# One step of a hybrid decoder layer on one Trainium2 core: the last two experts' rows summed on TensorE, and attention loads reordered

## The chip, the cores and the metric

The kernel runs on one core of one Trainium2 chip. The metric is device time in microseconds of that core. The kernel before took 845.5 us (median of 3 runs, 844.31 to 845.64).

## The reference

One layer serves two groups of tokens with the same weights: a prompt of 256 tokens and 8 sequences of 8 sampled tokens each (64 rows), the latter with 256 cached tokens each. An mLSTM branch and a forgetting-attention branch ("FoX") run in parallel and are merged, then comes a mixture of experts with 32 gated MLPs, two of them per token:

```
proj = rmsnorm(x) @ w_in                     # mq mk mv mo, gates, fq fk fv, ga gb
logit[t,s] = q.k/sqrt(D) + F_t - F_s         # FoX, causal; keys, values, F also from the cache pages
merged = sigmoid(ga)*branch_a + sigmoid(gb)*branch_b
x = x + merged @ w_out
hg  = silu(t @ w_gate[e]) * (t @ w_up[e])
x  += sum over the token's two experts of gate * (hg @ w_down[e])     # top-1 group, top-2 in it
```

Besides y the step returns the new keys, values and forget gates and the mLSTM states.

## The kernel before, in words

All work is written out per engine, with semaphores by name. There are 48 dense chunks of 1024 x 256 weights (12 sections, `mo` to `out`, four chunks each), and a chunk is two or three *units* of matmuls on PE. ACT and DVE split each chunk into a high and a low part. A table made by `stages()` hangs smaller steps behind the units; every engine runs its share of a step in that order.

**Attention of the sampled rows.** FS0 to FS4 are its steps, for sequence b = 0 to 7. FS0 (DVE) lays out the queries and new keys; FS1 (PE, then softmax on DVE and ACT) the logits; FS2 the transposes of the probabilities; FS3 the product with the values: 24 small matmuls over the three blocks of 128 rows, two pages of the cache and the new rows in `fv`; FS4 the transpose of the result. FP1 to FP3 do the same for a prompt head. Turn n of the loop in `stages()` runs FS3 and FP3 of n-2, FS2 and FP2 of n-1, FS1 and FP1 of n and FS0 of n+1, behind the units of `fv`, chunk 3, and of `bm`. In FS3(0) PE first waits until all units of `fv` are evicted and DVE has added their low halves (`unit_free_a`, `low_added`). POOL's queue loads the keys (`keys(b)`, two DMAs of 512 KB, one per page) and the values (`values(b)`) in the order keys, values of b = 0, 1, 2, ..., and stores the new v (`out_v_prompt`, `out_v_sample`) ahead of keys(3). Keys have two buffers: b = 0 and the odd ones share one in `fm`; b = 2, 4, 6 use one in `em`, which is free once the matmuls that read the activations there are done. keys(b) waits for FS1(b-2), keys(1) for FS1(0), keys(2) for all units of `fv`; values(b) waits for FS3(b-2).

**Experts.** A one-hot matmul sorts the tokens by expert; an expert takes up to 64 rows (`CAP`). SP streams 96 weight blocks of 1 MB (gate, up and down of 32 experts) into 21 slots. Block number n waits for a counter of PE's progress, `e_used`: from n = 17 to 27 for the (n-16)th group of matmuls, later for the group 20 before it. For expert v PE runs gate and up (`start(v)`, L2178 and L2180), the transposes of h (`turn_h`, in the middle of `start(v+1)`, L2189) and the down projection (`down`, L2198); ACT does silu (L1125), DVE the product (L1718) and the copy of the transposes (`htp`, L1734). `take_y(v)` evicts the 64 x 1024 result into one of two row buffers `yrow`: ACT the left half (L1118), DVE the right half (L1713); from v = 2 on it first waits until the store from that buffer two experts earlier has landed (`e_y_stored0`, `e_y_stored1`). POOL scatters the rows to `y_rows` in DRAM by an indirect DMA (L756), with addresses from a table that DVE writes once (`row_words`, L1683, event `rows_ready`). `late_words` on DVE makes the gate weights.

**Tail.** When all scatters have landed, SP and ACT load `y_rows` back (`rows_of_y`, L468, L469), for tile t = 0, 1 (128 tokens each) and t = 2 (the sampled rows, as 128 half rows): one copy per choice k. `either` then reads a flag and branches: `crowd` is for experts with more than 64 tokens, else nothing is left to do. DVE multiplies and adds the six tiles to x (L1763), and SP stores y.

## Time and profile before

| what | value |
|---|---|
| median of 3 runs | 845.5 us (844.31 to 845.64) |
| profiled execution | 841.31 us, of which span 839.7 us |
| PE busy | 737.7 us, 88% |
| DVE, ACT, POOL busy | 403.3, 298.4, 140.2 us |
| DMA | 202.58 MB, mean 241 GB/s |
| mean granted clock of PE | 0.972 |

The span goes from the first to the last instruction; the execution has 1.6 us around it. Shares of busy time are means over stages with different limits: the dense part, the attention, and the experts.

### The profile page before, as it was taken

The page shows a single profiled execution, that of the slowest core. Times are in us where ns is not written, and L with a number is a line of the kernel's source. Part 1 is how long each engine was busy: PE and PEld are TensorE (multiplying, and loading weights), DVE is VectorE, ACT ScalarE, POOL GpSimd, SP SyncE. Part 2 cuts the span into 40 slices and gives each one's busy share as a digit, 9 for nine tenths or more (in the row PEclk, how much of TensorE's full clock was granted, in tenths as well). Part 3 has the DMA queues.
Part 4 walks back from the last instruction along what each step waited for, and adds up shares of the span by engine and source line. Part 5 has one row for each costly group of instructions (what it writes and reads, how often), then busy time and mean ns, then how long its engine had stood idle before and what let it go on. Part 6 is the DMA issues. An engine that isn't in the chain of part 4 may idle for free.

```text
span 839.7 us, 14577 instructions
## 1 busy us (share of the span) xinstructions
PE 737.7 (88%) x5478; PEld 589.1 (70%) x5478; DVE 403.3 (48%) x939; ACT 298.4 (36%) x550; POOL 140.2 (17%) x247
## 2 busy tenths in 40 slices
PE   2999899999999999988789999896899999778780
PEld 1799899998666698987677889884665555334440
DVE  3476233565755456584465657754842222111223
ACT  5532645374533455554122225445221111110110
POOL 5001000001343200322122101000012222212210
PEclk9999999999999999999999999997899999999996
DMA  5244433324888642725485536875599999999985
GB/s 191 101 151 140 149 126 126 101 101 172 253 247 249 206 151 101 265 103 192 135 290 183 169 140 259 348 303 197 199 414 417 420 418 417 421 418 419 418 340 199
DMA packets 38186, 202.58 MB, mean 241 GB/s; under 512 B 7442, under 2 KB 7970, under 8 KB 18914
## 3 DMA queue, kind: packets, MB, share of 16 engines
q1 hardware_dynamic: 23938, 158.98, 49.0%
q0 software_dynamic: 13744, 41.32, 15.7%
q10 hardware_dynamic: 432, 1.31, 0.4%
q8 instruction: 46, 0.75, 0.4%
q14 instruction: 26, 0.21, 0.1%
HBM read 184.24 MB, written 23.12 MB: 247 GB/s over the span
## 4 chain that ended last, share of the span: by engine, by line
PE 59%; DMA 17%; DVE 12%; ACT 5%; issue 5%; POOLq 0%; POOL 0%; SPq 0%; DVEq 0%; ACTq 0%
PE bank L1816 21%; DMA fm<-in_w_moe 10%; PE bank L1820 9%; PE bank L2178 7%; DMA em<-in_w_moe 3%; PE bank L1806 3%; PE bank L2198 3%; DVE rm L1167 3%; PE bank L1978 2%; ACT rm L824 2%; PE bank L2062 2%; PE bank L1967 1%; PE bank L2150 1%; DMA fm<-in_cache_kT 1%; DMA fm<-y_rows 1%
## 5 line engine op out<-in xcount | busy, mean ns | idle before, releaser
L1816 PE MATMUL bank<-rm 128*128 128x320 f32 x1344 | 206.0, 311 | 2.6 <-ACT fm L852 1.6
L1816 PEld LDWEIGHTS bank<-rm 128*128 128x128 f32 x1344 | 197.4, 188 | 7.0 <-issue 3.1
L1167 DVE TENSOR_TENSOR rm<-fm,rm 128x2048 fp32r<-128x2048 f32 x48 | 110.0, 2292 | 71.8 <-ACT rm L824 71.2
L1820 PE MATMUL bank<-rm 128*128 128x256 f32 x960 | 120.8, 284 | 2.4 <-DVE fm L1558 2.4
L1820 PEld LDWEIGHTS bank<-rm 128*128 128x128 f32 x960 | 116.9, 191 | 3.3 <-issue 2.9
L2178 PE MATMUL bank<-fm,em 128*64 128x256 f32 x368 | 92.6, 397 | 18.1 <-DMA fm<-in_w_moe 12.8
L824 ACT ACTIVATE rm<-fm 128x2048 fp32r<-128x2048 f32 x48 | 91.9, 1915 | 17.0 <-PE bank L1816 11.1
L2178 PEld LDWEIGHTS bank<-fm,em 128*64 128x64 f32 x368 | 49.2, 141 | 53.8 <-issue 31.5
L2180 PE MATMUL bank<-fm,em 128*64 128x256 f32 x320 | 81.4, 401 | 0.0
L1125 ACT ACTIVATE fm<-bank 64x256 f32<-64x256 f32 x32 | 12.0, 376 | 137.6 <-PE bank L2180 137.6
L756 POOL DMA_INDIRECT y_rows<-fm,im x32 | 28.9, 903 | 166.7 <-DVE fm L1713 166.7
L2180 PE MATMUL bank<-em 128*64 128x256 f32 x192 | 46.3, 384 | 0.0
L684 POOL DMA_DIRECT2D fm<-in_state_C x32 | 17.6, 550 | 164.4 <-DVE fm L1320 119.2
L2180 PEld LDWEIGHTS bank<-fm,em 128*64 128x64 f32 x320 | 43.0, 142 | 0.0
L1806 PE MATMUL bank<-rm 128*128 128x256 f32 x320 | 42.9, 286 | 0.0
L1399 DVE SCALAR_TENSOR_TENSOR fm<-fm,bank 128x257 f32<-128x257 f32 x64 | 28.0, 479 | 30.4 <-PE bank L1978 29.5
L1718 DVE TENSOR_TENSOR fm<-bank,fm 64x256 f32<-64x256 f32 x32 | 13.6, 426 | 60.2 <-ACT fm L1125 60.1
L1734 DVE COPY fm<-bank 128x128 f32<-128x128 f32 x32 | 9.3, 291 | 66.4 <-PE bank L2189 66.3
L1806 PEld LDWEIGHTS bank<-rm 128*128 128x128 f32 x320 | 40.0, 191 | 1.6 <-DVE fm L1558 1.0
L2178 PE MATMUL bank<-em 128*64 128x256 f32 x144 | 34.6, 383 | 4.3 <-DMA em<-in_w_moe 4.3
L2198 PE MATMUL bank<-em,fm 128*64 128x512 f32 x144 | 34.1, 593 | 1.5 <-issue 0.9
L1713 DVE COPY fm<-bank 64x512 f32<-64x512 f32 x32 | 22.2, 694 | 26.9 <-PE bank L2198 26.9
(399 smaller groups left out, 989.4 us busy)
## 6 DMA issues: line engine op xcount, KB each, us to landing
fm<-in_w_moe SPq DMA_DIRECT2D x57, 1024.0 KB, 25.7
fm<-in_w_dense SPq DMA_DIRECT2D x48, 1024.0 KB, 4.9
em<-in_w_moe SPq DMA_DIRECT2D x39, 1024.0 KB, 27.1
fm<-in_state_C POOLq DMA_DIRECT2D x32, 257.0 KB, 5.2
out_C_sample<-fm POOLq DMA_DIRECT2D x32, 257.0 KB, 6.4
fm<-in_cache_v POOLq DMA_DIRECT2D x16, 512.0 KB, 4.5
fm<-in_cache_kT POOLq DMA_DIRECT2D x10, 512.0 KB, 5.7
em<-in_cache_kT POOLq DMA_DIRECT2D x6, 512.0 KB, 8.2
```

What stands on the lines that cost most here:

```text
L684: pool.dma_start(Cin[n % NCIN], A["state_C"][n % BS, n // BS]).then_inc(sem(f"cin_in{n % NCIN}"), 16)
L756: pool.indirect_dma_start(y_rows, bass.IndirectOffsetOnAxis(ap=row_i[:, v:v + 1].bitcast(U32), axis=0), yrow[v % NY], None, bounds_check=6 ...
L824: s(A_(pair[c % 2][0], cube(raw[c % RAW1], KC), ACT.Copy), sem("hi_done"))
L1167: s(TT(pair[c % 2][1], cube(raw[c % RAW1], KC), pair[c % 2][0], ALU.subtract), sem("split_done"))
L1399: done(STT(Cout[n % NCOUT][:, k, :], Cin[n % NCIN][:, k, :], dec8[:, HM * b + h:HM * b + h + 1], bank[bk][:, 0:DE], ALU.mult, ALU.add), bk)
L1713: CP(yrow[v % NY][:, D // 2:D], bank[4 + v % 2][CAP:2 * CAP, :]).then_inc(sem("e_y_right"), 1)
L1806: ins = mm(bank[b][:, 0:CW], samp[:, k, :], w[:, k, :], start=(k == 0 and i == 0), stop=(k == KC - 1 and i == 1))
L1816: ins = mm(bank[b][:, 0:NT], w[:, k, P * u:P * (u + 1)], a[:, k, :], start=first, stop=final)
L1820: ins = mm(bank[b][0:r, 0:CW], a[:, k, TILE0[u]:TILE0[u] + r], w[:, k, :], start=first, stop=final)
L2178: last_g = mm(bank[b][0:CAP, 0:FE], x[:, k, :], g[:, k, :], start=(k == 0), stop=(k == KC - 1), skip_group_check=True)
L2180: last_u = mm(bank[b][CAP:2 * CAP, 0:FE], x[:, k, :], u[:, k, :], start=(k == 0), stop=(k == KC - 1), skip_group_check=True)
L2198: ins = mm(bank[b][CAP * j:CAP * (j + 1), :], hT[:, k, :], w[:, k, 512 * j:512 * (j + 1)], start=(k == 0), stop=(k == 1), skip_group_check ...
```

## The change

It has two parts.

*Attention.* FS0(0) comes one unit earlier. keys(2) waits for one unit less (the last unit of `fv` reads its activations from elsewhere). On POOL's queue keys(b+2) now follow values(b), and keys(2) and keys(3) come right behind values(1). FS3 goes over the three blocks of rows in its outer loop, and the wait for `fv` stands only before the third.

*Experts 30 and 31.* Their rows are no longer scattered and loaded back. POOL clears `yrow` and scatters zero rows to their places first (`rows_out(30)`, `rows_out(31)`, ahead of expert 0's), so each buffer's counter is one store ahead, and `take_y(0)` and `take_y(1)` now wait for a store as well. Their results go to `y_last` in SBUF. DVE makes a 128 x 128 matrix of gate weights by lane for each of the two experts and each tile (`share_rows`, 18 instructions), PE transposes the six and DVE copies them (`take_shares`). At the end PE multiplies these with `y_last`, ten matmuls of 512 columns into five banks, and DVE adds the banks to x (`add_last`). SP and ACT load `y_rows` once expert 29's store has landed; ACT issues its loads ahead of its last eviction. DVE's additions now lie inside `calm`, behind the branch of `either`.

```diff
@@ -114,7 +114,7 @@
-    after("fv", 2, 2).append(("FS0", 0, 0))
+    after("fv", 2, 1).append(("FS0", 0, 0))
     for n in range(HF + 2):
@@ -368,6 +368,13 @@
         crowd_h = im[:, 8:10]
+        last_ranks = cube(fm[:, base_masks + 1434:base_masks + 1440], 2)
+        last_shares = fm[:, base_masks + 1440:base_masks + 1452].rearrange("p (k t e) -> p k t e", k=2, t=3)
+        shares = [cube(slot[0][:, 384 * i:384 * (i + 1)], 3) for i in range(2)]
+        shares_T = [slot[0][:, 768 + 384 * i:768 + 384 * (i + 1)] for i in range(2)]
+        lanes, other_share = slot[0][:, 1536:1536 + P], slot[0][:, 1664:1664 + P]
+        y_last = [slot[1][:, 512 * i:512 * (i + 1)] for i in range(2)]
+        sum_banks = ((0, 2), (6, 7), (4,))
@@ -657,7 +664,7 @@
                 if b == 2:
-                    pool.wait_ge(sem("unit_full"), units(first("bm"))[0])
+                    pool.wait_ge(sem("unit_full"), units(first("bm"))[0] - 1)
                 elif b:
@@ -709,15 +716,20 @@
             values(0)
-            for b in range(1, BS):
+            keys(1)
+            values(1)
+            keys(2)
+            keys(3)
+            for b in range(2, BS):
                 if b == 3:
...
                     out(O["v_sample"], fv[0:NS, 2, :], "v_stored")
-                keys(b)
                 values(b)
+                if b + 2 < BS:
+                    keys(b + 2)
@@ -743,6 +755,12 @@
+            def rows_out(v):
+
+                pool.indirect_dma_start(y_rows, bass.IndirectOffsetOnAxis(ap=row_i[:, v:v + 1].bitcast(U32), axis=0),
+                                        yrow[v % NY], None, bounds_check=6 * P - 1, oob_is_err=False)\
+                    .then_inc(sem(f"e_y_stored{v % NY}"), 16)
+
@@ -751,11 +769,20 @@
                         pool.wait_ge(sem("rows_ready"), 1)
+                        for w in (NE - 2, NE - 1):
+                            rows_out(w)
+                    if v == NE - 4:
+
+                        pool.wait_ge(sem("e_used"), unit(NE - 5, 1) + 1)
+                        nc.gpsimd.memset(shares_T[0], 0.0)
+                        nc.gpsimd.memset(shares_T[1], 0.0)
+                        nc.gpsimd.iota(lanes, pattern=[[0, 2], [1, CAP]], base=0, channel_multiplier=0,
+                                       allow_small_or_imprecise_dtypes=True).then_inc(sem("iota_ready"), 1)
+                    if v >= NE - 2:
+                        continue
                     pool.wait_ge(sem("e_y_left"), v + 1)
                     pool.wait_ge(sem("e_y_right"), v + 1)
-                    pool.indirect_dma_start(y_rows, bass.IndirectOffsetOnAxis(ap=row_i[:, v:v + 1].bitcast(U32), axis=0),
-                                            yrow[v % NY], None, bounds_check=6 * P - 1, oob_is_err=False)\
-                        .then_inc(sem(f"e_y_stored{v % NY}"), 16)
+                    rows_out(v)
                 for u in range(NY):
@@ -771,6 +798,7 @@
             pool.wait_ge(sem("xs_ready"), 1)
+            g(nc.gpsimd.memset(y_area, 0.0))
             run_experts()
@@ -1113,9 +1141,10 @@
                 act.wait_ge(sem("e_used"), unit(v, 2) + 1)
-                if v >= NY:
-                    act.wait_ge(sem(f"e_y_stored{v % NY}"), 16 * (v // NY))
-                A_(yrow[v % NY][:, 0:D // 2], bank[4 + v % 2][0:CAP, :], ACT.Copy).then_inc(sem("e_y_left"), 1)
+                if v < NE - 2:
+                    act.wait_ge(sem(f"e_y_stored{v % NY}"), 16 * (v // NY + 1))
+                left = yrow[v % NY][:, 0:D // 2] if v < NE - 2 else y_last[v % 2][0:CAP, :]
+                A_(left, bank[4 + v % 2][0:CAP, :], ACT.Copy).then_inc(sem("e_y_left"), 1)
@@ -1127,10 +1156,10 @@
                     sorted_more((4 * (v - 2), 4 * (v - 2) + 2))
-            take_y(NE - 1)
             for u in range(NY):
...
             rows_of_y(act, 1)
+            take_y(NE - 1)
@@ -1695,6 +1724,10 @@
                 s(TSC(pairs[0:NS, 2:4], crowd3[0:NS, 2, :], row_no[0:NS, :], None, ALU.subtract), sem("chosen"))
+                for k in range(2):
+                    s(CP(last_ranks[:, k, :], scal[3 * k]))
+                    s(TT(last_shares[:, k, :, :], hot[k][:, :, NE - 2:NE], wts[:, :, k:k + 1].broadcast_to([P, 3, 2]),
+                         ALU.mult))
                 s(CP(flag_i, most[0:1, 0:1]))
@@ -1705,12 +1738,35 @@
+            def share_rows():
+
+                dve.wait_ge(sem("iota_ready"), 2)
+                for i in range(2):
+                    for t in range(3):
+                        r = ROWS[t]
+                        for k, out in enumerate((shares[i][0:r, t, :], other_share[0:r, :])):
+                            s(TSC(out, lanes[0:r, :], last_ranks[0:r, k, t:t + 1], last_shares[0:r, k, t, i:i + 1],
+                                  ALU.is_equal, ALU.mult))
+                        s(TT(shares[i][0:r, t, :], shares[i][0:r, t, :], other_share[0:r, :], ALU.add),
+                          sem("chosen") if (i, t) == (1, 2) else None)
+
+            def take_shares():
+
+                dve.wait_ge(sem("router_full"), 8)
+                for i in range(2):
+                    s(CP(shares_T[i][:, 0:2 * P], bank[6 + i][:, 0:2 * P]))
+                    sides = shares_T[i][:, 2 * P:3 * P].rearrange("p (r h) -> p r h", h=2)
+                    for h in range(2):
+                        rows = slice(CAP * h, CAP * (h + 1))
+                        s(CP(sides[rows, :, h], bank[6 + i][rows, 2 * P:2 * P + NS]), sem("chosen") if i + h == 2 else None)
+
...
                 dve.wait_ge(sem("e_used"), unit(v, 2) + 1)
-                if v >= NY:
-                    dve.wait_ge(sem(f"e_y_stored{v % NY}"), 16 * (v // NY))
-                CP(yrow[v % NY][:, D // 2:D], bank[4 + v % 2][CAP:2 * CAP, :]).then_inc(sem("e_y_right"), 1)
+                if v < NE - 2:
+                    dve.wait_ge(sem(f"e_y_stored{v % NY}"), 16 * (v // NY + 1))
+                right = yrow[v % NY][:, D // 2:D] if v < NE - 2 else y_last[v % 2][CAP:2 * CAP, :]
+                CP(right, bank[4 + v % 2][CAP:2 * CAP, :]).then_inc(sem("e_y_right"), 1)
@@ -1734,6 +1790,10 @@
                     half_words()
+                if e == NE - 4:
+                    share_rows()
+                if e == NE - 2:
+                    take_shares()
                 if e == 1:
@@ -1751,17 +1811,38 @@
-
-            either(dve, crowd, dve.nop)
+                add_rows((0, 1, 2))
+
+            def add_rows(ts, final=True):
+
+                for t in ts:
+                    n = D if t < 2 else D // 2
+                    dve.wait_ge(sem(f"rows_of_y{t}"), 32)
+                    for k in range(2):
+                        w = wts[:, t, k:k + 1] if t < 2 else by_half[:, k:k + 1]
+                        s(STT(xe[:, t, 0:n], gat[2 * t + k][:, 0:n], w, xe[:, t, 0:n], ALU.mult, ALU.add),
+                          sem("y_done") if k and final else None)
+
+            def add_last(t):
+
+                dve.wait_ge(sem("router_full"), 9 + t)
+                for j, b in enumerate(sum_banks[t]):
+                    w = slice(512 * j, 512 * (j + 1))
+                    s(TT(xe[:, t, w], xe[:, t, w], bank[b][:, :], ALU.add),
+                      sem("y_done") if j + 1 == len(sum_banks[t]) else None)
             dve.wait_ge(sem("xe_in"), 16 * 2)
-            for t in range(3):
-                n = D if t < 2 else D // 2
-                dve.wait_ge(sem(f"rows_of_y{t}"), 32)
-                for k in range(2):
-                    w = wts[:, t, k:k + 1] if t < 2 else by_half[:, k:k + 1]
-                    s(STT(xe[:, t, 0:n], gat[2 * t + k][:, 0:n], w, xe[:, t, 0:n], ALU.mult, ALU.add),
-                      sem("y_done") if k else None)
+            counted = dict(s.seen)
+
+            def calm():
+                s.seen = dict(counted)
+                add_rows((0, 1), False)
+                add_last(0)
+                add_last(1)
+                add_rows((2,), False)
+                add_last(2)
+
+            either(dve, crowd, calm)
@@ -2047,15 +2128,15 @@
                 b = st[1]
-                if b == 0:
-
-                    pe.wait_ge(sem("unit_free_a"), units(first("fv") + CPS)[0] - n_low(first("fv") + CPS))
-                    pe.wait_ge(sem("low_added"), n_low(first("fv") + CPS))
                 pe.wait_ge(sem("fs_pt"), b + 1)
...
                 claim(st, 4)
-                for h in range(HF // 2):
-                    for j in range(3):
+                for j in range(3):
+                    if b == 0 and j == 2:
+
+                        pe.wait_ge(sem("unit_free_a"), units(first("fv") + CPS)[0] - n_low(first("fv") + CPS))
+                        pe.wait_ge(sem("low_added"), n_low(first("fv") + CPS))
+                    for h in range(HF // 2):
                         for i in range(2):
@@ -2240,10 +2321,32 @@
                         .then_inc(sem("router_full"), 1)
+                if v == NE - 3:
+                    pe.wait_ge(sem("chosen"), 4)
+                    for i in range(2):
+                        for t in range(3):
+                            r = ROWS[t]
+                            ins = nc.tensor.transpose(bank[6 + i][:, P * t:P * t + r], shares[i][0:r, t, :], ident[0:r, 0:r])
+                    ins.then_inc(sem("router_full"), 1)
                 if v == 0:
...
+
+            pe.wait_ge(sem("chosen"), 5)
+            for i in range(2):
+                pe.wait_ge(sem("e_y_left"), NE - 1 + i)
+                pe.wait_ge(sem("e_y_right"), NE - 1 + i)
+                for t in range(3):
+                    w = shares_T[i][:, P * t:P * (t + 1)]
+                    if t < 2:
+                        for h in range(2):
+                            rows = slice(CAP * h, CAP * (h + 1))
+                            ins = mm(bank[sum_banks[t][h]][:, :], w[rows, :], y_last[i][rows, :], start=(i == 0), stop=(i == 1))
+                    else:
+                        ins = mm(bank[sum_banks[t][0]][:, :], w, y_last[i], start=(i == 0), stop=(i == 1))
+                    if i == 1:
+                        ins.then_inc(sem("router_full"), 1)
```

Three places in the order of the instructions show it. The first is on PE, FS3(0) (`fm 32x128`, 24 matmuls) behind the last unit of `fv` (`rm 128x256`), up to FS2(1) (`fm 128x64`) and FS1(2) (`32x264`). Before:

```order
L1806 MATMUL bank<-rm 128x256
L2062 MATMUL bank<-fm 32x128 [waits values_in0,fs_pt,bank_free4,low_added,unit_free_a]
L2062 MATMUL bank<-fm 32x128 x23
L2044 MATMUL bank<-fm 128x64 [waits bank_free5,fs_prob]
L2044 MATMUL bank<-fm 128x64
L2044 MATMUL bank<-fm 64x64
```

and now:

```order
L1887 MATMUL bank<-rm 128x256
L2143 MATMUL bank<-fm 32x128 [waits bank_free4,values_in0,fs_pt]
L2143 MATMUL bank<-fm 32x128 x15
L2143 MATMUL bank<-fm 32x128 [waits low_added,unit_free_a]
L2143 MATMUL bank<-fm 32x128 x7
L2125 MATMUL bank<-fm 128x64 [waits bank_free5,fs_prob]
L2125 MATMUL bank<-fm 128x64
```

Sixteen of the 24 no longer stand behind the wait for `fv`. The second is on POOL, from the packing of expert 2's tokens (`COPY em<-fm`) to the first scatter. Before:

```order
L738 TENSOR_LOAD im
L738 ISA x2
L744 ISA [waits e_used]
L744 COPY em<-fm 128x512
L756 DMA y_rows<-fm,im 768x1024 [waits e_y_right,e_y_left,rows_ready]
```

and now:

```order
L750 TENSOR_LOAD im
L750 ISA x2
L756 ISA [waits e_used]
L756 COPY em<-fm 128x512
L760 DMA y_rows<-fm,im 768x1024 [waits rows_ready]
L760 DMA y_rows<-fm,im 768x1024
L760 DMA y_rows<-fm,im 768x1024 [waits e_y_right,e_y_left]
```

Two scatters stand ahead of expert 0's, and they wait for the table alone. The third is on DVE, from `row_words` over the eviction of expert 0 to the start of `late_words`. Before:

```order
L1718 TENSOR_TENSOR fm<-bank,fm 64x256 [waits e_silu]
L1683 TENSOR_SCALAR im<-bank 64x32 [waits router_full]
L1713 COPY fm<-bank 64x512 [waits e_used,rows_ready]
L1734 COPY fm<-bank 128x128 [waits e_hT_full]
L1688 TENSOR_REDUCE em<-em 128x3 [waits router_exps]
```

and now:

```order
L1774 TENSOR_TENSOR fm<-bank,fm 64x256 [waits e_silu]
L1712 TENSOR_SCALAR im<-bank 64x32 [waits router_full]
L1769 COPY fm<-bank 64x512 [waits e_y_stored0,e_used,rows_ready]
L1790 COPY fm<-bank 128x128 [waits e_hT_full]
L1717 TENSOR_REDUCE em<-em 128x3 [waits router_exps]
```

The eviction has a third wait, for the store of zero rows.

## Rows read from the trace of the kernel before

**Rows 1.** The page: the span, and GB/s in 40 equal slices of it.
```profile
span 839.7 us, 14577 instructions
...
GB/s 191 101 151 140 149 126 126 101 101 172 253 247 249 206 151 101 265 103 192 135 290 183 169 140 259 348 303 197 199 414 417 420 418 417 421 418 419 418 340 199
```

**Rows 2.** Timeline of PE (start us, us, line, count [idle <-releaser]), attention.
```profile
385.12 1.98 PE L2027 MATMUL bank<-fm 128*32 128x264 f32 x16 [1.76 <-DVE fm L1466]
...
409.84 4.48 PE L2062 MATMUL bank<-fm 128*32 128x128 f32 x48 [4.52 <-DVE fm L1529]
...
414.57 1.97 PE L2027 MATMUL bank<-em,fm 128*32 128x264 f32 x16
...
423.81 2.81 PE L2062 MATMUL bank<-fm 128*32 128x128 f32 x48
...
429.60 1.98 PE L2027 MATMUL bank<-fm 128*32 128x264 f32 x16 [2.65 <-DMA fm<-in_cache_kT]
...
454.19 1.98 PE L2027 MATMUL bank<-fm 128*32 128x264 f32 x16
...
458.94 0.52 PE L2008 MATMUL bank<-fm 128*128 128x128 f32 x3 [1.23 <-DVE fm L1493]
...
468.02 1.97 PE L2027 MATMUL bank<-em,fm 128*32 128x264 f32 x16
```

**Rows 3.** Timeline of DVE in the attention: bank 4's copy, fv's last addition.
```profile
405.26 0.28 DVE L1438 COPY fm<-bank 128x128 f32<-128x128 f32 x1
...
409.32 0.41 DVE L1529 TENSOR_TENSOR fm<-bank,fm 64x256 f32<-64x256 f32 x1
```

**Rows 4.** Timeline of POOL in the attention: keys(3).
```profile
419.99 1.82 POOL L664 DMA_DIRECT2D fm<-in_cache_kT  x2 [1.67 <-issue]
```

**Rows 5.** Timeline of DVE at the start of the experts.
```profile
612.91 0.18 DVE L1683 TENSOR_SCALAR im<-bank 64x32 int32<-64x32 f32 x1 [2.64 <-PE bank L2218]
613.13 0.69 DVE L1713 COPY fm<-bank 64x512 f32<-64x512 f32 x1
615.05 0.29 DVE L1734 COPY fm<-bank 128x128 f32<-128x128 f32 x1 [1.23 <-PE bank L2189]
```

**Rows 6.** Tile y_rows from 600 to 760 us: the scatters.
```profile
L756 POOL DMA_INDIRECT y_rows<-fm,im x23: 899/899/994, 614.8 to 755.4; - x23
...
DMA to landing us min/median/max: 6.2/6.5/7.6
```

**Rows 7.** Tile y_rows, the last scatter alone.
```profile
L756 POOL DMA_INDIRECT y_rows<-fm,im x1: 899/899/899, 821.2 to 821.2; - x1
DMA to landing us min/median/max: 2.6/2.6/2.6
```

**Rows 8.** Timeline of PE: the down projection of expert 1.
```profile
616.72 1.89 PE L2198 MATMUL bank<-fm 128*64 128x512 f32 x8
```

**Rows 9.** Tile in_w_moe: the load issued at 625.9 us.
```profile
DMA to landing us min/median/max: 6.1/6.1/6.1
```

**Rows 10.** Tile in_w_moe: the load issued at 605.5 us, behind idle DMA engines.
```profile
DMA to landing us min/median/max: 4.8/4.8/4.8
```

**Rows 11.** Tile y_rows: the scatter of expert 29, issued at 812.0 us.
```profile
DMA to landing us min/median/max: 6.4/6.4/6.4
```

**Rows 12.** Timeline of the tail.
```profile
819.68 0.69 DVE L1713 COPY fm<-bank 64x512 f32<-64x512 f32 x1 [2.08 <-PE bank L2198]
...
823.83 0.80 SPq L468 DMA_DIRECT2D fm<-y_rows  x2
...
828.80 2.60 DVE L1763 SCALAR_TENSOR_TENSOR em<-fm,em 128x1024 f32<-128x1024 f32 x2 [8.43 <-DMA fm<-y_rows]
...
832.77 4.18 DVE L1763 SCALAR_TENSOR_TENSOR em<-fm,em 128x1024 f32<-128x1024 f32 x4 [1.36 <-DMA fm<-y_rows]
```

**Rows 13.** Groups by line: an addition with one operand in PSUM.
```profile
L1534 DVE TENSOR_TENSOR fm<-bank,fm 128x320 f32<-128x320 f32 x1 | 0.5, 492 | 0.0
```

**Rows 14.** Timeline of PE: two matmuls on the two halves of the rows.
```profile
278.16 1.00 PE L1978 MATMUL bank<-fm 64*128 64x257 f32 x4
```

## The prediction

> **What bounds the kernel now.** I read the page's head first, then the timeline of PE, and only where PE stands idle the timelines of the engine that it waits for. The span is 839.7 us, and the GB/s line shows two regimes [rows 1]: up to the 29th slice (some 609 us) the DMA engines are rarely full and the order of PE, DVE and ACT sets the pace; from there to the 38th slice they move 414 to 421 GB/s without a pause. That is the stream of expert weights. So a microsecond saved before 609 us reaches the end only if the stream starts earlier by as much; one lost at its start is lost for good; and behind the last weight there is a tail.
>
> **Attention.** PE stands idle three times that the change touches [rows 2]. It waits 1.76 us for FS0(0), which DVE runs behind the low half of fv; 4.52 us before FS3(0), which waits for DVE's last addition of fv at 409.32 [rows 3]; and 2.65 us before FS1(3) at 429.60 for the keys of sequence 3, which POOL issued only at 419.99, behind values(2) and the output of v [rows 2 to 4].
>
> - FS0(0) one unit earlier: DVE has its copies done before PE ends unit (fv,2,2), so FS1(0) follows at once. Gain 1.76 us, and DVE's chain behind it moves with it: the bank-4 copy of 405.26 to 403.5, the last fv addition of 409.32 to 407.56 [rows 3].
> - FS3(0), page rows first: it starts when bank 4 is free, some 0.7 us after the shifted copy starts (404.2). Two thirds of its usual 2.81 us [rows 2] end at 406.1, before the addition ends (409.32 - 1.76 + 0.41 = 407.97). The last third, 0.94 us, runs from 408.0. FS2(1)'s transposes take 0.3, so FS1(2) starts at 409.3 where it started at 414.57 [rows 2]: gain 5.3, the 1.76 included. At the pace of before's FS3(0), 4.48 us for the whole [rows 2], the last third takes 1.5 and the gain is 4.7; if DVE's chain does not move with FS0(0) either, it is 4.7 - 1.76 = 2.9.
> - keys(3) is now issued after FS1(1), some 18 us earlier than 419.99, so the 2.65 us go. Not all is gained: DVE, which splits a dense chunk in this turn, is late next. The same turn without a key wait took 468.02 - 454.19 = 13.83 us and has a wait of 1.23 for DVE at 458.94; this one took 429.60 - 414.57 = 15.03 [rows 2]. Gain 1.2 (bounds 0 and 2.65).
> - The other moves on POOL's queue (keys(4) to keys(7) ahead of the values) cost nothing: the two DMAs of a pair take 1.82 us to issue [rows 4], and no later turn waits for keys or values.
>
> Sum for the attention: **-6.5 us**, bounds -2.9 and -7.95 (5.3 + 2.65). Up to the experts everything is ordered by PE, DVE and ACT, so this carries.
>
> **Start of the experts.** Here the change adds a wait. Two scatters of zero rows are issued first, and they cannot start before the row table (rows_ready, DVE at 612.91 + 0.18); take_y(0) on DVE and ACT now waits until the first has landed. POOL starts a scatter 1.0 us after the event (the first at 614.8, DVE's copy ended at 613.13 + 0.69) [rows 5, 6]: 614.05. The 23 scatters of 600 to 760 us landed 6.2 to 7.6 us after their start, with weights beside them; the last of all, with nothing beside it, after 2.6 [rows 6, 7]. I take the median 6.5: 620.55, where DVE copied at 613.13. Behind the blocked copy stands htp(1) on DVE, 615.05 [rows 5]; it now ends at 620.55 + 0.69 + 0.29 + gaps = 621.6, and down(1) on PE, at 616.72 [rows 8], starts there: 4.9 us late. PE idles those 4.9 us; after the idle 4.52 us of 409.84, FS3 took 4.48 us instead of 2.81 [rows 2], so I add 1.67. The load that waits for the next expert's matmuls was issued at 625.9 and landed 6.1 us later [rows 9]; in an empty queue a load lands after 4.8 [rows 10], so it had 1.3 us to spare. 4.9 + 1.7 - 1.3 = **+5.3 us**, lost from a stream that is full from there on [rows 1]. Bounds: +0.8 (landing after 2.6 us; the two longer steps in DVE's late_words still shift PE by some 2.1) and +6.4 (7.6 us).
>
> By the Trainium skill (DMA: Bandwidth & Descriptors, Anatomy of one DMA) a DMA from POOL takes about 2.0 us plus its bytes at 436 GB/s; that is an estimate of 2.6 us for 256 KB, which the row of the last scatter agrees with and the 23 others do not, and the sum by it is that of the first rival.
>
> The memset of y_area on POOL delays packed(1), which PE needs only a whole expert later: 0. share_rows (18 DVE instructions), take_shares (6) and POOL's two memsets and iota stand where DVE and POOL wait for PE, which waits for weights: 0. Without that cover DVE's 24, at most 0.29 us each by the 128x128 copy [rows 5], would cost up to 7 us.
>
> **The tail.** The rows are fetched after the store of expert 29, issued at 812.01 and landed 6.4 us later, at 818.4 [rows 11]; before, after the last one, at 823.83 [rows 12]. DVE began its first tile 5.0 us after that issue (828.80) and its second 8.9 us after (832.77) [rows 12]. So now 823.4 and 827.3. Six transposes in front of the last expert delay PE by some 0.7 us, hidden by that wait. The two additions of tile 1 take 2 x 1.31 (the 2.60 of tile 0's pair), and tile 2's two take 1.56 (4.18 - 2.62) [rows 12]. New are five additions of 128x512 from PSUM: 0.49 for 320 columns [rows 13] and 0.69 for a 512-column copy [rows 12] bound them; I take 0.72 with the step's gap. 827.3 + 2.6 + 1.45 + 1.45 + 1.55 + 0.72 = 835.1, where DVE ended at 832.77 + 4.18 = 836.95. **-1.85 us**; bounds -2.9 (0.5 each) and -0.6 (the store lands after 7.6 us). PE's ten one-hot matmuls come right behind the last down projection (820.3): the nearest are two matmuls on 64-row halves, four records of 257 columns in 1.00 us [rows 14], so one of 512 columns takes about 1.0 us and the ten 10. PE has tile 0 at 827.4 and tile 1 at 829.4, DVE wants them at 829.9 and 831.4: cost 0, with 2 us to spare.
>
> **Sum**: -6.5 + 5.3 - 1.85 = -3.05 us. The profiled execution took 841.31 us (span 839.7), so 838.3; the median of the three runs is 845.5, 4.2 us above it, so the forecast is **842.5 us**.
>
> **The rivals.**
> 1. *The zero rows land quickly.* At 614 us the queue of weights is short; if the scatter lands after 2.6 us, the loss is 0.8: -6.5 + 0.8 - 1.85 = -7.5, **838.0 us**. For it: the last scatter's row [rows 7]. Against: not one of 23 in the stage below 6.2 [rows 6]. 15%.
> 2. *DVE's branch comes into the open* (slower). The branch that chooses the crowd or the calm way stood in DVE's idle 8.43 us ahead of the first addition [rows 12]; now the adds wait for it right behind the last eviction, which ends at 821.1 (819.68 + 0.69 + 0.7). With the second tile's rows at 827.3 it costs nothing up to some 3.6 us; each microsecond beyond counts fully. If it fills the whole 8.43 us, the adds start at 829.5 and need 10.4 us: 839.9 instead of 836.95, so -6.5 + 5.3 + 2.95 = +1.75, **847.3 us**. For it: no row shows its price. Against: it is one register load and a jump. The Trainium skill (Runtime: NRT & Kernel Launch, Instruction fetch mechanics) has a rule for it: a taken branch to code that is not at hand has to fetch that code by DMA before the engine goes on; the calm code now lies behind the crowd loop. No run here shows it yet. 12%.
> 3. *Half of the attention's gain stays away*: FS3(0) keeps its slow clock, and the key wait moves to DVE altogether, the lower bound: -2.9 + 5.3 - 1.85 = +0.55, **846.1 us**, no difference. For it: DVE and ACT form the chain between 388 and 409 us. Against: everything in that chain moves with FS0(0). 18%.
>
> **How the numbers follow.** The forecast has 48%, the three rivals 15, 12 and 18, and 7% are left for what I don't see. What can be told from no change is 0.2%, 1.7 us. The forecast's own range is 840 to 845 (its bounds, not all at once), and some four fifths of it is faster by more than 1.7 us. Faster: 0.39 + 0.15 + 0.03 from the third rival + 0.02 = 0.59; slower: 0.12 + 0.04 + 0.02 = 0.18; the rest, 0.23, the same. The range goes from the first rival to the second, 838 to 847.5; beyond it lie about 2 in 10.
>
> **What the changed profile would show.** Attention right: no idle time ahead of FS1(0) and FS1(3), FS3(0) with its wait in its last third, and the last FS4 some 6.5 us earlier. Start of the experts right: a wait of DVE and ACT for y_rows of 7 us at the first eviction, PE idle 4 to 5 us ahead of down(1), and a hole of some 5 us in the GB/s near 630 us. Were there no hole, the first rival holds. Tail right: y_rows loads at about 5 us ahead of the last eviction's old place, DVE's first add within 3 us of its last eviction, and 3.6 us of new additions; a gap of over 4 us between eviction and first add, with the rows long landed, is the second rival. A time above 847.5 or below 838 would make the working wrong, not only a size.

## The result and the profile after

The changed kernel takes **836.26 us** (median of four runs, 835.94 to 838.31) against 844.9 for the kernel before in the same comparison: ratio 0.9906, 95% interval [0.9883, 0.9929], so some 8 us faster, where 842.5 (838.0 to 847.5) was forecast. (A gain in us is here always the median of before times the ratio's distance from 1.) A second comparison gave 838.05 against 844.31, ratio 0.992 [0.9901, 0.9939]. Against the profile of before ([rows 1]) the profiled span is only 4.7 us shorter; the end of the experiments shows part of the reason, and part stays open.

In the rows PE is TensorE (PEld its weight loads), DVE VectorE, ACT ScalarE, POOL GpSimd, and SPq the queue on which SyncE issues the weight loads.

**The page.** Span and GB/s in 40 slices of the changed kernel, as in [rows 1].

```profile
span 835.0 us, 14670 instructions
...
GB/s 193 102 152 153 138 133 120 102 102 171 253 249 252 201 159 102 227 115 224 237 244 245 125 80 322 353 228 214 268 302 391 419 418 419 418 419 419 418 397 222
```

The weight stream fills earlier (268 in the 29th slice instead of 199), but the 30th and 31st slices show 302 and 391 where 414 and 417 stood: the stream has a hole.

**The attention, timeline of PE** (start us, us, line, count, idle before and its releaser), answering [rows 2].

```profile
383.13 1.98 PE L2108 MATMUL bank<-fm 128*32 128x264 f32 x16
...
404.04 1.94 PE L2143 MATMUL bank<-fm 128*32 128x128 f32 x32 [0.69 <-DVE fm L1468]
407.66 1.07 PE L2143 MATMUL bank<-fm 128*32 128x128 f32 x16 [1.68 <-DVE fm L1558]
...
408.98 1.97 PE L2108 MATMUL bank<-em,fm 128*32 128x264 f32 x16
...
421.31 1.98 PE L2108 MATMUL bank<-fm 128*32 128x264 f32 x16
...
425.80 0.52 PE L2089 MATMUL bank<-fm 128*128 128x128 f32 x3 [0.97 <-DVE fm L1522]
...
434.88 1.97 PE L2108 MATMUL bank<-em,fm 128*32 128x264 f32 x16
```

FS1(0) follows at once; FS3(0) has two thirds done before the last addition of fv and one third behind it; FS1(2) starts at 408.98 (forecast 409.3). The 2.65 us wait for keys ahead of FS1(3) is gone, and 0.97 of it comes back one turn later as a wait for DVE.

**The start of the experts**: timelines of PE, DVE, ACT and POOL, answering [rows 5, 6, 8].

```profile
602.40 1.94 PE L2279 MATMUL bank<-em,fm 128*64 128x512 f32 x8 [0.61 <-DVE fm L1790]
...
614.29 3.68 PE L2279 MATMUL bank<-fm 128*64 128x512 f32 x8 [4.96 <-DVE fm L1790]
617.91 4.06 PE L2231 MATMUL bank<-rm 128*128 128x320 f32 x20
...
605.35 0.18 DVE L1712 TENSOR_SCALAR im<-bank 64x32 int32<-64x32 f32 x1 [2.63 <-PE bank L2299]
613.13 0.69 DVE L1769 COPY fm<-bank 64x512 f32<-64x512 f32 x1 [7.60 <-DMA y_rows<-fm,im]
613.86 0.29 DVE L1790 COPY fm<-bank 128x128 f32<-128x128 f32 x1
...
613.10 0.59 ACT L1147 ACTIVATE fm<-bank 64x512 f32<-64x512 f32 x1 [10.85 <-DMA y_rows<-fm,im]
...
606.41 0.99 POOL L760 DMA_INDIRECT y_rows<-fm,im  x1 [7.66 <-DVE im L1712]
```

The first scatter of zeros starts at 606.41 and lands 6.6 us later (forecast 6.5); DVE and ACT stand at the first eviction until then, DVE's next copy feeds down(1), and PE idles 4.96 us (forecast 4.9).

**The same stretch in windows** (from:to us, length; busy us and count of PE, PEld, DVE, ACT, POOL; granted clock, DMA share, GB/s).

```profile
605.00:610.00 5.00, 4.33 (x38) 2.50 (x36) 0.18 (x1) 0.00 (x0) 1.91 (x2) 1.00 1.01 419
610.00:615.00 5.00, 0.71 (x2) 0.33 (x4) 1.67 (x7) 0.97 (x2) 0.34 (x1) 0.77 1.01 413
615.00:620.00 5.00, 5.00 (x17) 2.63 (x14) 3.94 (x13) 0.94 (x2) 1.18 (x2) 0.54 0.78 279
620.00:625.00 5.00, 5.00 (x41) 3.52 (x41) 1.28 (x3) 0.53 (x2) 1.53 (x2) 1.00 0.42 174
625.00:630.00 5.00, 5.00 (x34) 3.21 (x30) 1.61 (x3) 1.41 (x3) 0.72 (x1) 1.00 0.60 200
630.00:635.00 5.00, 5.00 (x43) 3.29 (x43) 1.27 (x3) 0.44 (x1) 0.80 (x2) 1.00 1.01 419
```

PE leaves its idle time at a granted clock of 0.54 (nearly all at 1.2 GHz, of its two levels 1.2 and 2.4), and from the window of 615 on the stream lacks freed buffers: against 419 GB/s the three windows from 615 lack 140, 245 and 219, which is 5 x 604 / 419 = 7.2 us of streaming. That is nearly all that the attention had won. PE's pass over expert 2 begins at 621.90, 0.13 us later than before. That the loads wait for PE shows in the timeline of SP's queue, where the same five loads take 7.7 us longer to be issued (the kernel before, then the changed one):

```profile
617.29 10.66 SPq L491 DMA_DIRECT2D fm<-in_w_moe  x5
...
609.73 18.35 SPq L498 DMA_DIRECT2D fm<-in_w_moe  x5
```

**The tail**, timelines of POOL, SP's queue, DVE and PE, answering [rows 11, 12].

```profile
810.14 0.90 POOL L760 DMA_INDIRECT y_rows<-fm,im  x1 [2.56 <-DVE fm L1769]
...
816.54 0.80 SPq L475 DMA_DIRECT2D fm<-y_rows  x2
...
819.10 0.69 DVE L1769 COPY fm<-bank 64x512 f32<-64x512 f32 x1 [2.08 <-PE bank L2279]
821.53 2.60 DVE L1823 SCALAR_TENSOR_TENSOR em<-fm,em 128x1024 f32<-128x1024 f32 x2 [1.74 <-DMA fm<-y_rows]
824.71 2.61 DVE L1823 SCALAR_TENSOR_TENSOR em<-fm,em 128x1024 f32<-128x1024 f32 x2 [0.57 <-DMA fm<-y_rows]
827.35 2.85 DVE L1831 TENSOR_TENSOR em<-em,bank 128x512 f32<-128x512 f32 x4
830.24 1.54 DVE L1823 SCALAR_TENSOR_TENSOR em<-fm,em 128x512 f32<-128x512 f32 x2
831.81 0.69 DVE L1831 TENSOR_TENSOR em<-em,bank 128x512 f32<-128x512 f32 x1
...
818.99 1.99 PE L2345 MATMUL bank<-fm 64*128 64x512 f32 x8
820.90 1.12 PE L2347 MATMUL bank<-fm 128*128 128x512 f32 x2
```

The rows are fetched ahead of the last eviction, DVE begins to add 1.74 us after it instead of 8.43 ([rows 12]), and the end comes 15.9 us after the last eviction's start, where it came 20.0 after.

### The profile page after: what moved, and what is told of

Read it like the earlier page. It is cut to its first block, busy times and chain, and to the rows that moved or that the text cites. A ratio compares the mean times of both kernels' runs of the same rounds, so it can differ in the third digit from the quotient of the medians.

```text
span 835.0 us, 14670 instructions
## 1 busy us (share of the span) xinstructions
PE 749.2 (90%) x5504; PEld 595.6 (71%) x5504; DVE 413.9 (50%) x972; ACT 298.5 (36%) x550; POOL 141.9 (17%) x251
## 4 chain that ended last, share of the span: by engine, by line
PE 64%; DMA 14%; DVE 11%; ACT 5%; issue 4%; SPq 1%; DVEq 0%; POOL 0%; ACTq 0%; POOLq 0%
PE bank L1897 21%; PE bank L1901 11%; PE bank L2259 8%; DMA fm<-in_w_moe 7%; PE bank L2279 4%; PE bank L1887 4%; DMA em<-in_w_moe 3%; DVE rm L1196 2%; PE bank L2059 2%; DMA out_C_sample<-fm 2%; PE bank L2231 2%; ACT rm L852 2%; PE bank L2143 1%; PE bank L2048 1%; DMA fm<-y_rows 1%
## 5 line engine op out<-in xcount | busy, mean ns | idle before, releaser
L1897 PEld LDWEIGHTS bank<-rm 128*128 128x128 f32 x1344 | 198.9, 189 | 5.7 <-issue 3.1
L1901 PE MATMUL bank<-rm 128*128 128x256 f32 x960 | 123.8, 289 | 2.4 <-DVE fm L1587 2.4
L1901 PEld LDWEIGHTS bank<-rm 128*128 128x128 f32 x960 | 119.9, 196 | 3.3 <-issue 2.9
L1887 PE MATMUL bank<-rm 128*128 128x256 f32 x320 | 42.9, 287 | 0.0
L1887 PEld LDWEIGHTS bank<-rm 128*128 128x128 f32 x320 | 40.0, 192 | 1.6 <-DVE fm L1587 1.5
L1147 ACT ACTIVATE fm<-bank 64x512 f32<-64x512 f32 x32 | 18.9, 590 | 55.4 <-PE bank L2279 44.5
```

The costliest lines, as they stand in the source:

```text
L1147: A_(left, bank[4 + v % 2][0:CAP, :], ACT.Copy).then_inc(sem("e_y_left"), 1)
L1887: ins = mm(bank[b][:, 0:CW], samp[:, k, :], w[:, k, :], start=(k == 0 and i == 0), stop=(k == KC - 1 and i == 1))
L1897: ins = mm(bank[b][:, 0:NT], w[:, k, P * u:P * (u + 1)], a[:, k, :], start=first, stop=final)
L1901: ins = mm(bank[b][0:r, 0:CW], a[:, k, TILE0[u]:TILE0[u] + r], w[:, k, :], start=first, stop=final)
```

## The experiments

The theory behind the first four, formed from the profile of the changed kernel: the change is three separate things (the attention wins 7 to 8 us, the wait for the zero rows costs about 7, the tail wins 4), and the second can be avoided. The rival: the stream has slack, or is dry for other reasons, and the parts are not what they seem. There are twelve runs: eight new kernels, the kernel before three times and the changed one once. Seven were timed against the kernel before on the same chip; the other five (no_fs3, no_fs0, no_keys, before_b, before_c) are one profiled execution each.

**The attention alone.** The kernel before with the four edits of `stages`, `keys`, POOL's order and `FS3`.

> Only the attention's part of the change (FS0(0) earlier, FS3 by blocks of rows, the order of keys and values, keys(2)'s wait). Theory: the experts start 7.6 us earlier, as they did in the changed kernel (down(0) at 602.40 instead of 609.96), and nothing takes it back, so the weight stream ends about 7 us earlier and so does the kernel: 7 us under before, about 837.5. Rival: the stream has no use for an earlier start (it then waits for free buffers, as in the changed kernel around 620 us), and the time lies within 2 us of before.

836.32 against 844.01, ratio 0.9914 [0.9893, 0.9935]: 7.3 us faster. down(0) started at 602.64. The theory holds: with nothing behind it that takes it back, the gain reaches the end.

**The experts' part alone.** The changed kernel with those four edits undone.

> Only the experts' part of the change. Theory: DVE's first eviction waits some 7.6 us for the zero rows, PE stands 5 us ahead of down(1) and then runs at half clock for another 2.6; the load that waits for PE had about 1.3 us to spare, so the stream loses 5 to 6.5 us; the tail behind the last eviction is 4 us shorter. Together 1 to 3 us slower than before. Rival: the stream has much more to spare than 1.3 us and the hole costs nothing; then the tail's 4 us are seen whole and the kernel is 4 us faster than before.

846.49 against 844.01, ratio 1.0029 [1.0015, 1.0043]: **2.4 us slower**. This part of the change is a loss by itself. In its profile down(0) came at 612.24 and the last eviction 218.1 us later, some 8 more than the 209.7 of the kernel before (5 to 6.5 were expected).

**Both zero scatters from buffer 1.**

```diff
-                                        yrow[v % NY], None, bounds_check=6 * P - 1, oob_is_err=False)\
-                    .then_inc(sem(f"e_y_stored{v % NY}"), 16)
+                                        yrow[v % NY if v < NE - 2 else 1], None, bounds_check=6 * P - 1, oob_is_err=False)\
+                    .then_inc(sem(f"e_y_stored{v % NY if v < NE - 2 else 1}"), 16)
```

(and the counts that `take_y` and the loads wait for, 32 more on buffer 1 and none on buffer 0)

> The changed kernel with both scatters of zero rows taken from buffer 1, so that the first eviction (into buffer 0) has nothing to wait for and the second, some 5 us later, finds its store landed. The same rows are written. Theory: no idle time ahead of down(1), no hole in the stream between 617 and 628 us, and the 7 us that the attention gained reach the end: about 829 us, 7 us under the changed kernel. Rival: the hole has another cause (free buffers, loads in a fixed order), stays, and the time is that of the changed kernel, 836.

836.99 against 844.01, ratio 0.9917 [0.9895, 0.9938]: the expected 829 did not come, and the time is the one that the rival named. Timelines of PE, ACT and POOL:

```profile
609.88 1.89 PE L2279 MATMUL bank<-fm 128*64 128x512 f32 x8
611.70 1.73 PE L2231 MATMUL bank<-rm 128*128 128x320 f32 x10
616.86 2.81 PE L2231 MATMUL bank<-rm 128*128 128x320 f32 x10 [3.43 <-ACT fm L1139]
...
615.75 0.59 ACT L1147 ACTIVATE fm<-bank 64x512 f32<-64x512 f32 x1 [5.25 <-DMA y_rows<-fm,im]
616.37 0.44 ACT L1139 ACTIVATE fm<-bank 128x320 f32<-128x320 f32 x1
...
607.13 0.99 POOL L760 DMA_INDIRECT y_rows<-fm,im  x1 [7.66 <-DVE im L1712]
```

The first eviction is free and down(1) runs without idle time and at full clock; but the two scatters now share the buffer of the second eviction, which waits for both, 615.75 - 607.13 = 8.6 us after the first was started. What stands behind it on ACT is a copy of sorted rows, on which PE waits 3.43 us. A hole is still there: 108 and 356 GB/s in the windows from 620 and 625, against 419 some 4.5 us of streaming. The wait had moved by one eviction, not gone; from down(0) to the last eviction it took 214.9 us, 1.8 less than in the changed kernel. So the run can't tell the theory from its rival.

**No zero scatter at all: the row buffer cleared in the attention.** Twelve plain stores of zeros over the whole buffer, at 477.68 us, where the DMA engines have little to do (125 and 80 GB/s in the changed kernel's slices there); no eviction waits for them.

```diff
+            zeros = fm[:, base_raw + 30464:base_raw + 30976]
+            g(nc.gpsimd.memset(zeros, 0.0))
+            for i in range(6):
+                for h in range(2):
+                    pool.dma_start(y_rows[P * i:P * (i + 1), 512 * h:512 * (h + 1)], zeros).then_inc(sem("e_y_stored0"), 16)
...
-                        for w in (NE - 2, NE - 1):
-                            rows_out(w)
+                        pool.wait_ge(sem("e_y_stored0"), 16 * 12)
...
-            g(nc.gpsimd.memset(y_area, 0.0))
```

(with `take_y` waiting only from expert 2 on, as before the change; the load of the second norm's row waits for the stores too)

> The changed kernel without the two scatters of zero rows: instead POOL clears all of the row buffer in memory with twelve plain stores of 256 KB in the attention's last stage (some 475 to 490 us), where the DMA engines are nearly idle, so no eviction waits for a store of zeros. The output is the same. Theory (the zero stores' landing is what opens the hole in the weight stream, at the first eviction in the changed kernel and at the second with zeros_from_1): no idle time of PE between down(0) and expert 3 beyond what the kernel before had, no slice under 400 GB/s between 605 and 800 us, and the time is the attention's gain plus the tail's, 7.2 + 4.0 us under before: about 833 us. Rival (the stream would run dry there in any case, since it waits for free buffers): a hole stays, time 836 to 837 as with the change.

**830.9 us** against 844.31, ratio 0.9842 [0.9823, 0.9862]: 13.3 us faster than before and 7.2 faster than the changed kernel on the same chip. It is also 2 us under the 833 that was expected. Windows, as above, and the five loads of SP's queue:

```profile
610.00:615.00 5.00, 5.00 (x33) 3.30 (x28) 3.98 (x16) 1.52 (x4) 0.38 (x2) 1.00 1.01 401
615.00:620.00 5.00, 5.00 (x43) 3.06 (x43) 0.78 (x2) 0.59 (x2) 1.35 (x2) 1.00 1.01 424
620.00:625.00 5.00, 5.00 (x32) 3.49 (x30) 1.97 (x4) 1.57 (x4) 0.90 (x1) 1.00 1.02 418
625.00:630.00 5.00, 5.00 (x40) 2.69 (x38) 1.34 (x4) 0.38 (x1) 0.61 (x1) 1.00 1.01 415
...
611.07 10.67 SPq L498 DMA_DIRECT2D fm<-in_w_moe  x5
```

There is no hole, PE is busy throughout at full clock, and the five loads are issued as fast as before the change. Taking away the wait takes away the hole: it comes from the wait for the zeros' landing, and the stream had room for the whole gain of the attention.

**The tail alone.** The same early clearing with the attention as before.

> The experts' part of the change with the row buffer cleared early (as in zeroed_early), and the attention as before: the tail alone. Theory: the experts start and the stream run as in the kernel before; from the last eviction to the end it takes 16 us instead of 20, so the kernel is 4 us faster than before, 840. Rival: zeroed_early gained 13.4 us, of which the attention alone gave 7.2; if the rest, 6.2, is all the tail's, this kernel takes 838 and the extra 2 us are to be seen somewhere else than behind the last eviction.

839.49 against 843.96, ratio 0.995 [0.9931, 0.9969]: 4.2 us faster, and the end comes 837.4 - 821.67 = 15.7 us after the last eviction. The gain's interval, 2.6 to 5.8 us, holds the theory's 4 and not the rival's 6.2. Where the extra 2 us of zeroed_early sit, no run shows; its own interval, 11.7 to 14.9 us, nearly reaches the sum of the two parts, 7.3 + 4.2 = 11.5.

**One edit of the attention undone at a time**, one execution each.

> The changed kernel with FS3 in its old loop order and the wait for fv ahead of all of FS3(0). Theory: PE idles some 3.4 us ahead of FS3(0) (it starts at 407.7 instead of 404.0) and takes 4.5 us at a lower clock, so FS1(2) starts at 412.8 instead of 409.0 (3.8 us of the 5.6 gained are this part's, 1.8 FS0's). Rival: DVE, which adds up fv, is the bound of this place, and FS1(2) moves by under 1.5 us.

> The changed kernel with FS0(0) at its old place; one look at the attention's places. Theory: PE waits 1.8 us ahead of FS1(0) again and everything behind it in the attention is 1.8 us later, FS1(2) at 410.8 instead of 409.0. Rival: the chain of DVE behind it does not move with FS0, then FS1(2) stays within 0.7 us of 409.0.

> The changed kernel with the old order of keys and values on POOL and keys(2)'s old wait; one look at the attention's places. Theory: PE again waits 2 to 4 us for the keys ahead of FS1(3), the turn from FS1(2) to FS1(3) takes 15 us instead of 12.3, the next one 12.3 instead of 13.6, so the experts start 1.4 us later than in the changed kernel. Rival: without the order the whole 2.7 us are lost at the experts' start.

Without the new FS3, timeline of PE (FS3(0), FS1(2)):

```profile
407.57 4.48 PE L2143 MATMUL bank<-fm 128*32 128x128 f32 x48 [4.26 <-DVE fm L1558]
...
412.30 1.97 PE L2108 MATMUL bank<-em,fm 128*32 128x264 f32 x16
```

Without the early FS0, timeline of PE (FS1(0), and FS1(2) as far as the window reached):

```profile
384.99 1.31 PE L2108 MATMUL bank<-fm 128*32 128x264 f32 x10 [1.76 <-DVE fm L1495]
...
411.55 0.64 PE L2108 MATMUL bank<-em,fm 128*32 128x264 f32 x4
```

Without the new order of keys and values, timelines of PE (FS1(2)) and POOL (keys(2)):

```profile
411.09 3.10 PE L2103 MATMUL bank<-em,fm 128*32 128x264 f32 x16 [2.27 <-issue]
...
404.63 1.79 POOL L671 DMA_DIRECT2D em<-in_cache_kT  x2 [12.60 <-issue]
```

FS3's part is worth 412.30 - 408.98 = 3.3 us at FS1(2), in idle time and in clock, as expected (3.8). FS0's is 2.6 there (expected 1.8): 1.9 at FS1(0), the rest behind a slower FS1(1), 3.15 us instead of 1.98. That need not be the edit's doing, since FS1(1) took 2.98 in a second execution of the changed kernel too (after_again, below), with FS1(2) at 410.20.

The keys came out in another place than either theory had it. Without the new order and the shorter wait PE does not wait ahead of FS1(3) but ahead of FS1(2), for keys(2): POOL issued the first half at 404.63 instead of 395.06, the second 0.9 us later, and each landed within 5.5 us. keys(2) stand right behind values(1) in both orders; what holds them back is their old wait for the last unit of `fv`. In the kernel before they were issued at 407.08 and nobody waited for them, because FS1(2) came only at 414.57. So the one-unit shorter wait, which looks like a detail, keeps the other edits from losing part of their gain: FS1(3) was at 425.08, 3.8 later than in the changed kernel, and the experts 3.8 later too (2.7 against the mean of the five executions with the new attention). Three single executions are too few to divide the 7.3 us more finely, as the next runs show.

**How far one execution stands for a kernel.** The kernels before and after again.

> The kernel before, unchanged. My sum stood on one execution of 841.31 us, while the timed runs of this kernel took 843.1 to 845.64. Theory A: that execution was one good draw of a spread that every execution of this kernel has, so a new profile lies near 843 to 846 and shows where 2 to 4 us sit that the old one does not have (I look in the expert stage first). Theory B: a profiled execution is shorter than a timed one by itself; then the new profile lies near 841 and the times again near 845.

> The kernel before once more, for a third profile of it. From down(0) to the last eviction the two profiles so far took 209.7 and 209.8 us, and from there to the end 20.0 and 19.9, while down(0) itself came at 609.96 and 610.83. Theory: the spread of the times (840.5 to 847.9) arises ahead of the experts, so here again 209.7 and 20, and what differs is down(0). Rival: the stage of the experts itself varies by more than 1 us.

> The kernel before, for a fourth profile, with the theory and the rival of before_b: 209.7 us from down(0) to the last eviction and 20 from there to the end, with down(0) itself somewhere between 609 and 614, or else a stage of the experts that varies by more than 1 us.

> The changed kernel itself, beside the others on one chip. Theory: its median is 0.99 times that of before, 836 to 837, and the places and lengths of its waits repeat: PE idle some 5 us ahead of down(1), a hole of some 7 us of streaming between 615 and 630 us, 16 us from the last eviction to the end (20 in the kernel before). Rival: the hole is a matter of one execution, and here it is under 4 us.

The first of these, timed too, took 844.49 against 844.01 (ratio 1.0005, [0.999, 1.002]); the changed kernel again 838.05, ratio 0.992 [0.9901, 0.9939], 1 us above what was expected. Its waits did repeat: PE idle 4.98 us ahead of down(1), a hole of some 6.4 us of streaming (314, 54 and 356 GB/s from 620 on), 16.1 us from the last eviction to the end. The rival (a hole under 4 us) falls. The places in all fourteen profiles, in us (start of down(0), start of DVE's last eviction, end of the span):

| kernel | down(0) | eviction | end | first to second | second to third |
|---|---|---|---|---|---|
| before | 609.96 | 819.68 | 839.7 | 209.7 | 20.0 |
| before_again | 610.83 | 820.62 | 840.5 | 209.8 | 19.9 |
| before_b | 611.71 | 823.04 | 843.2 | 211.3 | 20.2 |
| before_c | 612.06 | 822.71 | 842.8 | 210.7 | 20.1 |
| attention_only | 602.64 | 812.48 | 832.5 | 209.8 | 20.0 |
| tail_only | 612.12 | 821.67 | 837.4 | 209.6 | 15.7 |
| zeroed_early | 603.74 | 813.39 | 829.1 | 209.7 | 15.7 |
| moe_only | 612.24 | 830.31 | 846.4 | 218.1 | 16.1 |
| the change | 602.40 | 819.10 | 835.0 | 216.7 | 15.9 |
| after_again | 605.57 | 822.94 | 839.0 | 217.4 | 16.1 |
| zeros_from_1 | 603.12 | 818.00 | 834.4 | 214.9 | 16.4 |
| no_fs0 | 604.94 | 820.94 | 837.4 | 216.0 | 16.5 |
| no_fs3 | 605.76 | 822.24 | 837.9 | 216.5 | 15.7 |
| no_keys | 606.17 | 823.83 | 840.0 | 217.7 | 16.2 |

The last two columns vary little from one execution of a kernel to the next: the time from down(0) to the eviction by at most 1.6 us, the tail by 0.3. With the wait at the first eviction the experts take 217.1 us (mean of six), without any such wait 210.1 (mean of seven): +7.0. The tail is 16.0 instead of 20.0. What varies is down(0): the profile that the prediction was built on has it at 609.96, the earliest of the six with the old attention (mean 611.5); the five with the new one have 603.5 on average, so the attention's gain is 8.0. In the changed kernel part of that spread is PE's clock behind a short wait in the attention. Timeline of PE in after_again, the last third of FS3(0) and FS1(2):

```profile
408.89 1.07 PE L2143 MATMUL bank<-fm 128*32 128x128 f32 x16 [1.68 <-DVE fm L1558]
...
410.20 3.66 PE L2108 MATMUL bank<-em,fm 128*32 128x264 f32 x16
```

FS1(2) took 3.66 us here (granted clock 0.77 from 411 to 417 us) and 1.97 in the first profile of the same kernel (1.00), with the same 1.68 us of idle time in front. The wait ahead of that was longer here, 1.17 instead of 0.69; but zeroed_early, with the same code in this place, had exactly the first profile's two waits, 0.69 and 1.68, and was slow as well (0.79 from 405 to 411 us):

```profile
407.06 1.07 PE L2147 MATMUL bank<-fm 128*32 128x128 f32 x16 [1.68 <-DVE fm L1562]
...
408.38 3.66 PE L2112 MATMUL bank<-em,fm 128*32 128x264 f32 x16
```

Theory A of the first expectation stands in its first half (the execution was a quick one: 841.31, where 23 runs gave 840.48 to 846.0 with a median of 844.01), though the new profile, 842.02, is itself 1 us under the 843 to 846 it named. Of its second half, that the missing microseconds sit in the expert stage, 0.1 to 1.6 us come out: 209.8 in before_again, 211.3 and 210.7 in before_b and before_c. So the theory of before_b and before_c, that this stage takes 209.7 each time, does not hold, and in before_b its rival does.

## Why the prediction was wrong

The mechanisms came out as forecast in the main; the sizes did not. All three terms of the sum were too small, and two of them, the tail (bound -2.9) and the start of the experts (bound +6.4), measured outside their own bounds. The step that failed most is the tail: -1.85 us forecast, -4.0 to -4.2 measured. The other two errors, 0.8 to 1.5 us of gain too little in the attention and 1.7 to 1.9 us of loss too little at the start of the experts, nearly cancel, which is luck.

- **The attention, -6.5.** Measured alone: 7.3 us ([5.5, 9.0] from the interval), 8.0 by the places. FS1(2) and the DVE wait that follows the keys came where the working put them (5.6 for 5.3; 1.4 for 1.2, as 2.7 gained and 1.3 given back a turn later). The step's weak point was that the keys were priced by the wait of before, ahead of FS1(3), alone; the shorter wait of keys(2) has no price in it, and undone, it is keys(2) that PE waits for.
- **The start of the experts, +5.3.** Measured 7.2 (the changed kernel against zeroed_early) and 7.0 by the places. Landing (6.6 for 6.5) and idle time (4.96 for 4.9) were right. The half clock was not: down(1) and the sorting behind it lost 1.79 + 0.76 = 2.55 us, not 1.67, because it lasted beyond the one stage that the row of 409.84 us had measured (3.68 for down(1) where 1.89 stood before, 4.06 for the sorting where 3.30 stood). And the 1.3 us to spare, from the load issued at 625.9, were about 0.5: PE was 7.7 us late against an undisturbed start (7.56 gained at down(0), and expert 2 begun 0.13 later than before), and 7.2 were lost. The first rival (a quick landing, loss 0.8, no hole) falls with this. That its 838.0 us lie near the measured times is chance; the lower bound of 0.8 rested on a shift of 2.1 us for which the working names no row. By the Trainium skill (DMA: Bandwidth & Descriptors, Anatomy of one DMA) the estimate was 2.6 us; the scatter beside the full stream of weights took 6.6, and here the measurement decides.
- **The tail, -1.85: the step that failed most.** Measured alone -4.2, by the places -4.0. The additions took what the working says (7.79 us from the second tile's rows to the end of DVE, 7.8 forecast). What was mis-sized is when those rows arrive, put at 827.3 with the last eviction at 819.68 or a little later. Two steps are in it. The store of expert 29 was placed by that one execution, where its eviction lay 9.2 us ahead of the last one; in the other profiles of before it lay 10.7 to 12.5 ahead, in the changed kernel 10.5. In that execution PE ran expert 29 at a granted clock of 0.80 to 0.86 and took 7.54 us from its first matmul to its eviction; in the changed kernel the clock was 1.00 there and it took 5.94. In before_b the low clock fell on expert 30 (0.86 and 0.79 in the windows from 810 to 820 us, distance 12.5), in before_c on expert 28. And the second tile's rows took 8.17 us from the issue, not 8.9. Together 2.0 us. The ten matmuls took 6.0 us, not 10, which changed nothing, as forecast. Windows and timeline of DVE in the kernel before, then DVE in the changed one:

```profile
800.00:805.00 5.00, 2.65 (x14) 1.47 (x12) 0.69 (x1) 0.59 (x1) 1.52 (x2) 0.80 1.02 416
805.00:810.00 5.00, 5.00 (x34) 2.42 (x30) 0.72 (x2) 0.38 (x1) 0.00 (x0) 0.86 1.00 413
...
810.48 0.69 DVE L1713 COPY fm<-bank 64x512 f32<-64x512 f32 x1 [0.86 <-PE bank L2198]
...
808.61 0.69 DVE L1769 COPY fm<-bank 64x512 f32<-64x512 f32 x1 [0.86 <-PE bank L2279]
```

- **The level.** The forecast of 842.5 is 845.5 - 3.05: it starts from the median of three runs. In the comparison with the change the kernel before took 844.9 (four runs), in three others 843.96 to 844.31, so this start is 0.6 to 1.5 us too high. The one profiled execution did its harm in the tail, as said; and its down(0) is the earliest of six, which is part of why its profile lies only 4.7 us above that of the change. Timed against timed, the change is worth 6.8 to 7.9 us.
- **The second rival** (DVE's branch in the open, slower) did not come about: the gap between eviction and first addition is 1.74 us and ends with the rows' landing. What the branch takes within it, no run shows; so the rule of the Trainium skill (Runtime: NRT & Kernel Launch, Instruction fetch mechanics) is neither borne out nor refuted. **The third** (half of the attention's gain missing) falls with the attention alone.
- **Nothing for share_rows and take_shares** held: DVE does the 18 instructions from 797.65 to 804.1 us, of which PE spends 1.79 us waiting for weights and the rest on its own matmuls. They push DVE's eviction of expert 28 to 804.50, behind them, without anyone waiting for it: expert 29's comes at 808.61, straight behind PE.

**What stays open.** By the places the parts add up to -8.0 + 7.0 - 4.0 = -5.0 us, by the timed kernels to -7.3 + 7.2 - 4.2 = -4.3, while the changed kernel's two comparisons gave -7.9 [-9.9, -6.0] and -6.8 [-8.4, -5.1]. The other kernels agree with their sums by the places (zeroed_early -12.0 against -13.3, moe_only +3.0 against +2.4, zeros_from_1 -7.2 against -7.0). The sums fall 2 to 4 us short of the comparisons, so the mis-sized terms and the level explain only part of the distance from 842.5 to the measured time. In the sum by the places some of this is which executions were profiled: the four of the kernel before took 843.1 us on average, 1 to 2 us under its timed medians, the two of the changed kernel 838.5, where its medians are 836.26 and 838.05. The rest no run explains; the intervals of the timed parts, 1 to 2 us to either side each, leave room for it. Whether the hole is a little shorter in the timed runs of the changed kernel than in its profiles was not settled.

## What to carry to other kernels

A wait for a small transfer is priced by what lies behind the waiting instruction: 6.6 us of landing on DVE became 5 us of idle PE, 2.5 us lost to half clock and a hole of 7 us in a full stream, which took back nearly all that another part had won. Writes whose values are known beforehand (zeros) can be made where the DMA engines are idle, ahead of the stage, not at the point where their addresses become known. And a sum built on one execution should be checked against the places of several: here the expert stage repeated within 2 us and the tail within 1, while down(0) moved by 2 us in the kernel before and by 3 in the changed one.

## What the runs showed of the hardware

- Four matmuls of 512 columns on 64-row halves of the array took 1.99 us together, one on all 128 rows 1.12: four of them one behind the other at that pace would be 4.5, so the halves ran side by side. That agrees with the Trainium skill (TensorEngine Tiling (Array Packing), Available Configurations), which counts two tiles of 64 x 128; the row of the mLSTM taken for the estimate, 1.00 us for two matmuls of 257 columns [rows 14], had suggested none of it.
- The same waits of PE, 0.69 us ahead of FS3(0) and 1.68 us ahead of its last third, were followed by full clock in one execution (the changed kernel, FS1(2) in 1.97 us) and by a granted clock of 0.79 in another (zeroed_early, 3.66 us). The clock behind a short wait is not the same every time, and here it moved FS1(2)'s end by 1.7 us.
- A scatter of 64 rows beside the weights took 6.2 to 7.6 us from its start to landing [rows 6], and so it did with several at once: the two of zero rows in the changed kernel, started 1.3 us apart, landed 6.6 and 6.7 us after their own starts. In zeros_from_1, where a third followed 1.2 us behind, both were landed 8.6 us after the first's start, 7.3 after the second's.
